# Splitting the sums of inputs into three products and sharing the page work anew

**Trace summary.** How to read it: one execution, slowest core, us unless ns; L and a number is a source line. 1 busy time by engine, 2 the same in 40 slices (tenths; PEclk the granted TensorE clock), 3 DMA queues, 4 the chain that set the end, 5 groups by cost and what they waited for, 6 DMA issues and landing times.

```text
span 827.7 us, 10721 instructions; the slowest of 8 cores (815.5 to 827.7 us)
## 1 busy us (share of the span) xinstructions
PE 783.0 (95%) x4269; PEld 522.8 (63%) x4269; DVE 595.9 (72%) x687; ACT 425.7 (51%) x520; POOL 124.4 (15%) x114
## 2 busy tenths in 40 slices
PE   6999999999999999999998999999999998999985
PEld 6989999999633488565554555555545554554543
DVE  3457789899412135999886888888778777787796
ACT  2333121202201022788885676777666666666775
POOL 2155332243334000000110111101000000000000
PEclk9999999999999999999999999999999999999998
DMA  8999976669999989999999999999999999999981
GB/s 237 344 310 342 315 257 203 204 212 323 336 314 323 335 257 341 319 340 340 346 345 322 344 340 341 336 344 338 340 342 341 334 342 345 340 337 339 344 307 33
DMA packets 41398, 257.68 MB, mean 311 GB/s; under 512 B 5006, under 2 KB 5134, under 8 KB 15106
## 3 DMA queue, kind: packets, MB, share of 16 engines
q1 hardware_dynamic: 31716, 222.47, 79.5%
q0 software_dynamic: 9632, 34.52, 13.5%
HBM read 255.90 MB, written 1.07 MB: 310 GB/s over the span
## 4 chain that ended last, share of the span: by engine, by line
DMA 40%; PE 36%; DVE 15%; ACT 4%; issue 4%; SPq 1%; POOL 0%; ACTq 0%; DVEq 0%
DMA weight_slot<-wide 18%; DMA weight_slot_sums<-wide 16%; PE acc L1069 15%; PE acc L795 10%; PE acc L872 5%; DVE w_lo L1747 4%; PE acc L813 4%; DMA weight_slot<-w_in 3%; DVE page L1578 3%; DMA page<-cache_v,rows 3%; DVE s_raw L1580 2%; ACT w_hi L1266 2%; DVE w_lo_more L1747 2%; PE ps_n L895 1%; ACT w_hi_more L1266 1%
## 5 line engine op out<-in xcount | busy, mean ns | idle before, releaser
L1747 DVE TENSOR_TENSOR w_lo<-weight_slot,w_hi 128x1024 fp32r<-128x1024 f32 x94 | 112.7, 1221 | 34.6 <-ACT w_hi L1266 33.8
L1266 ACT ACTIVATE w_hi<-weight_slot 128x1024 fp32r<-128x1024 f32 x94 | 97.1, 1055 | 55.8 <-DMA weight_slot<-wide 51.8
L1069 PE MATMUL acc<-w_hi,in_hi 128*65 128x512 f32 x288 | 115.3, 400 | 8.9 <-DVE w_lo L1747 7.7
L1069 PE MATMUL acc<-w_hi,in_lo 128*65 128x512 f32 x288 | 113.6, 395 | 0.0
L1069 PE MATMUL acc<-w_lo,in_hi 128*65 128x512 f32 x288 | 113.3, 393 | 0.0
L1069 PE MATMUL acc<-w_hi,hid_hi 128*65 128x512 f32 x192 | 78.5, 409 | 9.5 <-DVE w_lo L1747 9.2
L1069 PE MATMUL acc<-w_hi,hid_lo 128*65 128x512 f32 x192 | 75.6, 394 | 0.0
L1069 PE MATMUL acc<-w_lo,hid_hi 128*65 128x512 f32 x192 | 75.6, 394 | 0.0
L795 PE MATMUL acc<-x_chunk,weight_slot 128*128 128x129 f32 x544 | 64.7, 279 | 8.9 <-DVE x_chunk L1423 5.2
L795 PEld LDWEIGHTS acc<-x_chunk,weight_slot 128*128 128x128 f32 x544 | 63.3, 195 | 10.3 <-DVE x_chunk L1423 5.4
L1069 PEld LDWEIGHTS acc<-w_hi,in_hi 128*65 128x65 f32 x288 | 39.1, 136 | 43.8 <-DVE w_lo L1747 16.7
(11 more groups left out here) (295 smaller groups left out, 1533.7 us busy)
## 6 DMA issues: line engine op xcount, KB each, us to landing
weight_slot<-wide SPq DMA_DIRECT2D x63, 1024.0 KB, 18.0
weight_slot_pages<-wide SPq DMA_DIRECT2D x30, 1024.0 KB, 17.1
weight_slot<-w_in SPq DMA_DIRECT2D x27, 1024.0 KB, 11.4
weight_slot_dead<-wide SPq DMA_DIRECT2D x22, 1024.0 KB
weight_slot_sums<-wide SPq DMA_DIRECT2D x22, 1024.0 KB
weight_slot_keys<-wide SPq DMA_DIRECT2D x21, 1024.0 KB
weight_slot_mix<-w_in SPq DMA_DIRECT2D x7, 1024.0 KB
x_rest<-x_rest SPq DMA_DIRECT2D x4, 770.0 KB, 12.7
```

Of the source, the lines that this page charges most:

```text
L1069: ins = pe.matmul(acc[0:TO, bank, :], x[:, t, :], w[:, k * BANK:(k + 1) * BANK], start=(m == FIRST_PIECE[e] and k == 0 and ins is None), s ...
L1266: act.activation(wide_hi(m), slot[slot_of(s)][:, at:at + PIECE], ACT.Copy).then_inc(whi_done, 1)
L1747: dve.tensor_tensor(wide_lo(m), slot[slot_of(s)][:, at:at + PIECE], wide_hi(m).bitcast(F32), ALU.subtract).then_inc(wlo_done, 1)
```

**Starting point.**

| what | before |
|---|---|
| time, median of 3 runs | 850.1 us (838.62 to 851.09) |
| profiled execution's own time | 829.48 us |
| its span (slowest of 8 cores) | 827.7 us (815.5 to 827.7) |
| PE busy | 783.0 us (95%) |
| DVE busy | 595.9 us (72%) |
| ACT busy | 425.7 us (51%) |
| POOL busy | 124.4 us (15%) |
| DMA moved | 257.68 MB, mean 311 GB/s |
| chain that ended last | DMA 40%, PE 36%, DVE 15%, ACT 4% |

**Reference program.**

```python
z = rmsnorm(h, g_mix) @ w_in
q, k, v, u, g = split(z)                      # 8 heads of 2x64 | 8x128 | 8x128 | 8x128 | 8x128
w = softmax(q1 @ k1.T + bias) - lam * softmax(q2 @ k2.T + bias)
o = rmsnorm(w @ v, g_sub) * (1.0 - lam_init)  # prompt: 512 keys; sample: 32 pages of 128 keys from the cache
u = gelu(u); gv = rmsnorm(gelu(g), g_v)
sg = u * (tril(W_s) @ gv + b)
h = h + concat(o, sg) @ w_out
h = h + square(relu(rmsnorm(h, g_ffn) @ w_up)) @ w_down
h = h + (p @ w_ple_proj) * sigmoid(rmsnorm(h, g_ple) @ w_ple_gate)
y = rmsnorm(h, g_final)
```

**Change tried.**

- The sums of inputs: x and the attention weights are split in a high part (a copy to float32r by ScalarE) and a low part (a subtraction on VectorE); three products stand for each one. x is split in pieces of two groups, with two buffers of them.
- The buffers of the pieces take the room of the six more page places; pages of keys and values now go round in six places.
- A pair of pages of values is weighed after each of the 16 sums.
- All pages of keys are scored by the end of the key stage (2, 4, 4, 4, 4, 4, 4 and 6 in the heads). Every second page from the fourth on is multiplied by GpSimd; VectorE reduces it. VectorE reads q from PSUM in its own multiplies; GpSimd reads the copy in SBUF.
- The softmax over the sample's scores comes at the start of the gate stage. The gate constants are fetched by ScalarE's queue, and the order of some slabs differs.

```diff
-RING, MORE = 6, 6
+RING = 6
...
+    return [(kind, g, n % RING) for n, (kind, g) in enumerate(order)]
...
+POOLED = tuple(range(3, NPG, 2))
+TIMES_BEHIND = {FETCHES[g + 3][:2]: g for g in POOLED}
+
+
+def pieces_before(g):
+
+    h, second = (g + 2) // 4, g % 4 == 1
+    return min(2 * h + (4 if second else 3), 2 * H)
...
+PAGES_IN_HEAD = (2, 4, 4, 4, 4, 4, 4, 6)
+
+PAIRS_IN_GATES = (0, 0, 0, 0, 0, 0, 0, 0)
+PAIRS_IN_SUMS = (1, 1, 1, 1, 1, 1, 1, 1, 1, 1, 1, 1, 1, 1, 1, 1)
...
+            def times_query(g):
+
+                pool.wait_ge(page_in[page_place(PAGE_K, g)], page_landed(PAGE_K, g))
+                pool.wait_ge(q_all_ready, 2)
+                pool.wait_ge(wlo_done, pieces_before(g))
+                keys_in = page_at(PAGE_K, g)
+                pool.tensor_tensor(keys_in, keys_in, q_all[:, :], ALU.mult).then_inc(k_times_pool, 1)
...
             for kind, g, _ in FETCHES[RING:]:
...
                 fetch(kind, g)
+                if (kind, g) in TIMES_BEHIND:
+                    times_query(TIMES_BEHIND[kind, g])
...
             def sum_inputs(ft):
 
                 bank = take_banks(E_X + ft)[0]
-                x = take_slab(X0 + ft // SLAB_K)
+                n, at = ft // PIECE_K, ft % PIECE_K * P
+                pe.wait_ge(xk_lo_done, n + 1)
                 for c in range(SEQ // P):
-                    ins = pe.matmul(acc[:, bank, :], x[:, c, ft % SLAB_K * P:(ft % SLAB_K + 1) * P],
-                                    wt[:, c, :, :].rearrange("p h n -> p (h n)"),
-                                    start=(c == 0), stop=(c == SEQ // P - 1))
+                    for x, w in ((xk_hi, wt_hi), (xk_hi, wt_lo), (xk_lo, wt_hi)):
+                        ins = pe.matmul(acc[:, bank, :], x[:, n % X_RING, c, at:at + P], w[:, c, :],
+                                        start=(c == 0 and x is xk_hi and w is wt_hi),
+                                        stop=(c == SEQ // P - 1 and x is xk_lo))
                 ins.then_inc(group_done, 1)
...
             for ft in range(KT):
                 sum_inputs(ft)
...
-                for g in range(weighed(ft - 1), weighed(ft), 2):
-                    weigh(g)
+                weigh_pairs(PAIRS_IN_SUMS[ft])
...
+            def input_hi(n):
+
+                act.wait_ge(slab_in[slot_of(X0 + n // 2)], landed(X0 + n // 2))
+                if n >= X_RING:
+
+                    act.wait_ge(group_done, E_X + PIECE_K * (n - X_RING + 1))
+                act.activation(xk_hi[:, n % X_RING, :, :], x_piece(n), ACT.Copy).then_inc(xk_hi_done, 1)
...
             def score(g):
 
-                dve.wait_ge(page_in[page_place(PAGE_K, g)], page_landed(PAGE_K, g))
-                if g == 0:
-                    dve.wait_ge(q_all_ready, 2)
                 keys_in = page_at(PAGE_K, g)
-                dve.tensor_tensor(keys_in, keys_in, q_all[:, :], ALU.mult).then_inc(k_times_q, 1)
-                dve.wait_ge(k_times_q, g + 1)
+                if g in POOLED:
+                    dve.wait_ge(k_times_pool, POOLED.index(g) + 1)
+                else:
+                    dve.wait_ge(page_in[page_place(PAGE_K, g)], page_landed(PAGE_K, g))
+                    if g == 0:
+                        dve.wait_ge(q_spread, 2)
+                    dve.tensor_tensor(keys_in, keys_in, ps_on[:, :, :].rearrange("p b n -> p (b n)"), ALU.mult).then_inc(k_times_q, 1)
+                    dve.wait_ge(k_times_q, g + 1 - sum(n < g for n in POOLED))
...
+            def input_lo(n):
+
+                dve.wait_ge(xk_hi_done, n + 1)
+                dve.tensor_tensor(xk_lo[:, n % X_RING, :, :], x_piece(n), xk_hi[:, n % X_RING, :, :].bitcast(F32),
+                                  ALU.subtract).then_inc(xk_lo_done, 1)
```

More of the change, by code:

```diff
@@ L217 @@
 PIECE = PIECE_K * BANK
+X_PIECES, X_RING = KT // PIECE_K, 2
 LAG = 11
@@ L265, in wide_bank @@
     return e if e < OUTS else e % 2 * 2
[L268 to L276, removed]
+PAGES_IN_HEAD = (2, 4, 4, 4, 4, 4, 4, 6)
+PAIRS_IN_GATES = (0, 0, 0, 0, 0, 0, 0, 0)
+PAIRS_IN_SUMS = (1, 1, 1, 1, 1, 1, 1, 1, 1, 1, 1, 1, 1, 1, 1, 1)
+assert 2 * (sum(PAIRS_IN_GATES) + sum(PAIRS_IN_SUMS)) == NPG
 MIX_PARTS = ((H, H + G // 2), (H + G // 2, KT), (0, H))
@@ L365, in build_layer @@
         page = r_pages.tensor("page", [P, RING, H * QK])
+        wt_lo = r_pages.again().tensor("wt_lo", [P, SEQ // P, H * OWN], F32R)
         wt = r_pages.tensor("wt", [P, SEQ // P, H, OWN])
@@ L381, in build_layer @@
         q_all = h_early.tensor("q_all", [P, H * QK])
-        mx_map = h_early.again()
         sc = h_early.tensor("sc", [P, SEQ])
@@ L400, in build_layer @@
         assert top.at >= dead_map.at
-        page_more = top.again().tensor("page_more", [P, MORE, H * QK])
+        sums_map = top.again()
         w_hi = top.tensor("w_hi", [P, W_RING, PIECE], F32R)
         w_lo = top.tensor("w_lo", [P, W_RING, PIECE], F32R)
+        xk_hi = sums_map.tensor("xk_hi", [P, X_RING, SEQ // P, PIECE_K * P], F32R)
+        xk_lo = sums_map.tensor("xk_lo", [P, X_RING, SEQ // P, PIECE_K * P], F32R)
+        wt_hi = sums_map.tensor("wt_hi", [P, SEQ // P, H * OWN], F32R)
+        assert sums_map.at <= top.at
         o_map = top.sub(KT * TC * 4)
@@ L445, in build_layer @@
         mx_part = top.tensor("mx_part", [P, 2 * H])
-        mx_col, mx_diag = mx_map.tensor("mx_col", [2 * H, 1]), mx_map.tensor("mx_diag", [2 * H, 2 * H])
         mx_all = top.tensor("mx_all", [P, 2 * H])
@@ L449, in build_layer @@
         kq = top.tensor("kq", [P, H])
+        mx_col, mx_diag = kq[0:2 * H, 0:1], ls_part[0:2 * H, 0:2 * H]
         s_self = top.tensor("s_self", [P, 2 * H])
@@ L472, in build_layer @@
         ps_t = ctx.enter_context(nc.psum_tensor("ps_t", [P, BANK], F32))
-        ps_o = ctx.enter_context(nc.psum_tensor("ps_o", [P, BANK], F32))
-        ps_n = ctx.enter_context(nc.psum_tensor("ps_n", [P, BANK], F32))
+        ps_on = ctx.enter_context(nc.psum_tensor("ps_on", [P, 2, BANK], F32))
+        ps_o, ps_n = ps_on[:, 0, :], ps_on[:, 1, :]
         proj = (acc[:, 1, :], acc[:, 3, :], ps_n, ps_o)
@@ L503, in build_layer @@
         own_kept = sem("own_kept")
-        page_in = [sem(f"page_in{s}") for s in range(RING + MORE)]
-        k_times_q, k_used, v_used = sem("k_times_q"), sem("k_used"), sem("v_used")
+        page_in = [sem(f"page_in{s}") for s in range(RING)]
+        k_times_q, k_times_pool = sem("k_times_q"), sem("k_times_pool")
+        k_used, v_used = sem("k_used"), sem("v_used")
         max_turned, max_diag, max_spread = sem("max_turned"), sem("max_diag"), sem("max_spread")
@@ L511, in build_layer @@
         w_turned, wt_ready = sem("w_turned"), sem("wt_ready")
+        wt_hi_done, wt_lo_done = sem("wt_hi_done"), sem("wt_lo_done")
+        xk_hi_done, xk_lo_done = sem("xk_hi_done"), sem("xk_lo_done")
         kq_ready, tail_done, self_ready = sem("kq_ready"), sem("tail_done"), sem("self_ready")
@@ L562, in page_at, with x_piece @@
         def page_at(kind, g):
-            place = page_place(kind, g)
-            return page[:, place, :] if place < RING else page_more[:, place - RING, :]
+            return page[:, page_place(kind, g), :]
         def half(i):
             return slice(i * HALF_K, (i + 1) * HALF_K)
+        def x_piece(n):
+            columns = slot[slot_of(X0 + n // 2)][:, :].rearrange("p (c n) -> p c n", n=BANK)
+            return columns[:, :, n % 2 * PIECE_K * P:(n % 2 + 1) * PIECE_K * P]
         PART_K = KT // X_PARTS
@@ L588, in slab @@
                     sp.wait_ge(wlo_done, 2 * (held - K0 + 1))
+                elif X0 <= held < V0:
+                    sp.wait_ge(xk_lo_done, 2 * (held - X0 + 1))
                 elif held >= 0:
@@ L624, in _ @@
                     rest(REST_BEHIND.index(s))
-            for s in range(K0, V0 + 3):
+            for s in range(K0, V0 + 2):
                 slab(s)
             slab(OUT0)
+            slab(V0 + 2)
             slab(V0 + 3)
             slab(OUT0 + 1)
+            slab(V0 + 4)
             slab(OUT0 + 2)
-            slab(V0 + 4)
             slab(OUT0 + 3)
@@ L702, in fetch @@
                     pool.wait_ge(k_used if before[0] == PAGE_K else v_used, before[1] + 1)
-                elif page_place(kind, g) >= RING:
-                    pool.wait_ge(group_done, E_GV)
                 pool.indirect_dma_start(
@@ L766, in take_slab @@
                 pe.wait_ge(slab_in[slot_of(s)], landed(s))
-                return slot[slot_of(s)][:, :].rearrange("p (k n) -> p k n", n=SLAB_K * P if X0 <= s < V0 else P)
+                return slot[slot_of(s)][:, :].rearrange("p (k n) -> p k n", n=P)
             def take_banks(group):
@@ L823, in spread_query @@
                 pe.wait_ge(rows_step, 2)
-                for half_h, bank in ((0, ps_s), (1, ps_t)):
+                pe.wait_ge(ss_root, 1)
+                for half_h, bank in ((0, ps_o), (1, ps_n)):
                     pe.matmul(bank[:, :], ones[:, :],
@@ L827, in spread_query, with sum_squares @@
```

(116 more changed lines are left out.)

**Estimate beforehand.** The prediction took DMA to bound the kernel: 4 us from the key stage plus 5 us from the dip, less about 2 us of idle DMA, gave 7 us of 850, so 843 us, with a range of 826 to 856 us.

**Outcome.** Run time went down by 1.0%.

The changed kernel took 844.09 us (median of 5 runs, 828.82 to 874.62) beside 850.1 us for the kernel before (median of 5 runs). Both medians contain executions in which the cores of a die ran at a lower granted clock, which the ratio leaves out, as does "the median core" of the experiments, the median span of the cores whose granted clock was at least 0.98 (0.96 for the two kernels in which PE has less work), over all runs of a kernel. The ratio is 0.9899, 95% interval 0.987 to 0.9929, so the change gives about 1%. The profiled execution took 828.82 us; its slowest core has a span of 827.0 us, and the median of its eight cores is 819.8 us (before: 827.7 and 823.2 us).

What follows compares the result with a forecast made beforehand.

Steps and rivals of the forecast that it cites:

- a shorter key stage: Key stage: VectorE's page work in a head falls from about 8.3 to 7.2 us; half credited, 4 us over seven heads.
- a dip in DMA's rate: At 290 to 310 us, where DMA falls to 258 GB/s: filling it was to give 5 us.
- idle DMA before the first weighing: Before the first pair of pages of values is weighed: DMA idle time, counted as a loss of about 2 us.
- PE's gain in the sums: Sums of inputs: a group falls from 3.63 to 2.76 us with twelve split products; sixteen groups give 14 us.
- As many pages ahead as now: Before the first weighing: with six places instead of twelve, six pages of values can be ahead, as many as before.
- The wait of 22.36 us: After 160 us: PE waits 22.36 us for the last page of values; spreading the weighing could remove most of it.
- Up to 40 us of PE's time: Sums, key stage and the 22 us wait together: the most PE could gain, mostly turning into waits for weight slabs.
- The rival of 867 us: Pages still take 22.36 us; 13 pairs need 97 us after 213 us, 17 us more; chance 0.06 of over 2% slower.
- The end follows DMA: From 310 to 786 us: bytes stay the same and DMA moves 319 to 346 GB/s, so DMA sets the end.
- Only idle DMA time that is filled counts: Whole kernel: only filling idle DMA time shortens it; 7 us of 850 was counted.

Runs made afterwards that it cites:

- the repeat: The changed kernel run once more, unaltered, on the chip of the first four experiments: median core 825.2 us against 831.6 for the kernel before.

**Why the prediction came close, and which of its steps were wrong.**

The prediction was 843 us, a gain of 7 us; 844.09 us and a ratio of 0.9899 (0.987 to 0.9929), a gain of about 1%, were measured. That little would change, because the end follows the transfers of the wide weights, held. The sum behind the 7 us (4 for a shorter key stage, 5 for a dip in DMA's rate that would fill, less 2 for idle DMA before the first weighing) did not come about term by term, so its closeness is in part luck.

**The main cause.** The gain comes from the three products in the sums of inputs. In the traces the sums fell from 76.6 to 73.0 us (median of four cores) while keys, gates, values and the wide stage kept their lengths. With the four full products put back, and the splits and the earlier release of the slabs of x that go with them gone, the sums took 78.4 us instead of 71.8, and the median core 838.1 us instead of 825.2 (the kernel before: 831.6). So the products together with that release are worth 12.9 us in the new layout, and the new layout with full products is 6.5 us slower than the kernel before.

**PE's gain in the sums: 14 us forecast.** A group was taken to fall from 3.63 us to twelve times 0.23, 2.76 us; it takes 2.98. Inside a group the products do come every 0.23 us (241.09, 241.32, 241.56 and 241.79 us in PE's timeline), but the step from the last product to the weighing takes 0.33, and such longer steps at the ends of a group, which the 24 products in 5.52 us of the wide stage do not show, were left out of the forecast. That leaves 16 x 0.65 = 10.4 us. Of these only 3.6 reached the end of the stage, because pages of values now hold PE up: on the slowest core 3.2 us at once at 236 us, and then 1 us more, since the group after it ran at a lower clock (3.99 us instead of 2.98). In the whole stage PE waited for pages 3.2 to 4.3 us on every core, against at most 2.1 us in the kernel before. With half of each page of values left out, these waits fell to 0.4 to 2.0 us and the sums took 67.8 us, against 71.8 with whole pages on the same chip; with two of the three products left out and all pages kept, they took 67.2 us. Either way some 4 us: in this stage PE and the arrival of pages are now nearly level.

**"As many pages ahead as now": wrong.** The forecast held that six places let six pages of values run ahead of the first weighing, as many as before. In the kernel before twelve had been asked for by 219 us, and the first pair was weighed at 233 us; in the changed kernel six had been by 190 us, and the seventh and eighth only at 222 and 224 us, behind the first weighing. They are the ones for which PE stands until 236 us. That six places instead of twelve cause this wait is read from the traces; no run had the three products and twelve places.

**The key stage: 4 us forecast, none came.** PE's time for the keys was 102.4 us before and 102.8 after. VectorE and PE were both nearly full (27.0 and 29.6 of 30 us), and PE set the pace; taking the multiply of every second page from VectorE bought no time, but room for the 7 pages that used to be scored in the gate stage. This share is not idle, though. With VectorE multiplying all 32 pages in the key stage, keys and gates took 17 us longer and the kernel 1.0107 times as long as the one before. The multiply takes 2.43 us on GpSimd and 1.21 us on VectorE, where q read from PSUM costs the same as q read from SBUF (1.213 and 1.216 us).

**The wait of 22.36 us: misread.** The forecast took 22.36 us in the chain of waits of the kernel before for a wait of PE. It was the time from the issue of a page to its arrival. PE's own idle time for pages in that stretch was 1.95 us; it was multiplying meanwhile. "Up to 40 us of PE's time" was thus 10 to 12 us. The rival of 867 us rested on the same number, as the time that each page would go on taking from issue to arrival; in the changed kernel the pieces of this kind in the chain are 12.48 and 9.48 us.

**"The end follows DMA": right for the wide stage, and the reason why the forecast was near.** The wide stage lasts 490 us before and after, with a DMA share of 1.00 and 340 GB/s. With a third of PE's work there left out (about 147 us), the median core gained 7.2 us over the kernel before, where the changed kernel alone gained 6.4 on another chip. And with two thirds of the products of the sums left out (31 us of PE's work), the median core took 826.2 us against 825.2 for the changed kernel. The Trainium skill, "HBM Reference", section "Specifications (TRN2)", states an effective 358 GB/s for each core; the trace is at 340, somewhat below.

**"Only idle DMA time that is filled counts": not wrong, but it has to be known which idle time opens.** By 185 us, in the key stage, DMA of the changed kernel had moved 52.4 MB against 49.6 (medians of the eight cores), since pages came earlier: a lead worth 8 us at 0.34 MB/us, twice what was forecast for this stage. The sums lost most of it: by 290 us it was 84.6 against 84.1 MB. At 245 to 260 us DMA fell to 274 GB/s on the slowest core, while slabs of the wide weights, one of which was fetched at 246 to 250 us before, waited until 276 to 281 us for the places of pages. The dip at 290 to 310 us did fill, as forecast, but it was smaller than the slowest core showed (258 GB/s there, 283 as the median of the eight cores; 331 after): an estimate of 3 us for 5. By 330 us the lead was 97.8 against 96.5 MB, 3.7 us, and the wide stage passed it on. Nor do bytes saved ahead of the wide stage count by themselves: with 8.4 MB of the values left out, 25 us at that rate, the median core gained 10.0 us over the kernel before, some 4 us more than the changed kernel did on another chip. DMA can only run as far ahead as there are free places, and the bytes saved turned into idle DMA (share 0.50 to 0.63 from 230 to 275 us). What counts is when the wide stage can start and how much of its weights is then in hand.

The forecast of 7 us was therefore made of one term of the right sign but too large (the dip) and one that did not come (the key stage), while PE's time in the sums, which it had written off, passed on 4 us. Not settled: the traces show 3.3 us between the medians of the cores (823.2 and 819.8), the repeat 6.4 us and the first runs 1%; a profile of each kernel is too few to place the remainder. Also open is which of the other parts (six places, the order of weighing, the order of slabs) costs the 6.5 us; they were not taken apart.

**What to carry to other kernels.**

Read a DMA piece in the chain of waits as the life of a transfer, and take what the waiting engine lost from its own timeline. When the last stage runs at full DMA rate, time saved on an engine ahead of it is worth only what it moves the start of that stage, or what it leaves in hand for it, whatever the busy share of PE says (95% here, and yet 147 us less of its work changed next to nothing). Count how many transfers can be under way before the first of their places comes free; fewer places can take back what a faster engine saves. And an engine relieved where another sets the pace gives room for work, not time: use the room, or expect nothing.

**What the runs showed of the hardware.**

PE's granted clock fell after a wait for DMA of 3.22 us: products of 512 columns started every 0.43 us (238.43, 238.85 in the timeline) instead of every 0.23 us for some 3 us, and the stretch from 230 to 245 us shows a mean of 0.89, between the levels of 1.2 and 2.4 GHz. In this stretch of the changed kernel the six cores with one wait of 3.0 to 4.0 us show 0.77 or 0.89; the two whose longest wait was 2.2 us stayed at 1.00. When it was run again, core 1, with waits of 2.54 and 1.17 us, stayed at 1.00:

```profile
230.00:245.00 15.00, 11.29 (x60) 6.50 (x59) 5.30 (x6) 2.71 (x3) 4.69 (x5) 1.00 1.00 324
```

But core 2, with one wait of 1.96 us, fell to 0.89, so the length of the wait alone does not decide it. The Trainium skill, "TensorE: Matmul & The Clock Gate", section "HAM oscillation — how this bites in real kernels", describes waits for DMA that send the array back to the lower clock; this trace agrees on the six cores. With the wide products cut by a third, PE's pauses brought its mean clock to 0.95 from 400 to 600 us, and it cost nothing, as DMA set the pace.
